# Weight units of 1 MiB fetched as two half transfers in a hybrid encoder layer on eight cores

### What does this kernel compute?

```python
def reference(x, mem, ...):
    h = x
    n = rmsnorm(h, g_mix); proj = n @ w_in                       # 2048 -> 3072
    u, v, xp = gelu(proj[..., :1024]), gelu(proj[..., 1024:2048]), proj[..., 2048:]
    ya = spatial_gating_unit(u, v, sgu_ln_g, sgu_ln_b, sgu_w, sgu_b)
    yb = multiscale_pool(xp, pool_w, pool_scale)
    h = h + concatenate([ya, yb], -1) @ w_out                    # 2048 -> 2048
    # cross-attention into 256 memory tokens, 4 heads of 512
    h = h + memory_cross_attention(h, mem, g_xattn, g_mem, w_q, w_kv, w_o)
    # PEER: 8 heads x top 16 of 128^2 experts, rows of two tables of 16384 x 2048 f32
    n = rmsnorm(h, g_peer)
    idx, gates = peer_retrieve(n, w_query, sub_keys)
    h = h + peer_experts(n, idx, gates, u_table, v_table)        # sum of g * v_e * gelu(u_e . n)
    return rmsnorm(h, g_final)                                   # (1, 512, 2048) float32
```

### What was edited?

Each unit is fetched by two transfers instead of one. The first brings blocks 0 and 1 of every partition, the second blocks 2 and 3: 4096 bytes per partition each, taken from the same host layout, so that the rows of one transfer lie 8192 bytes apart in device memory. Each half has its own set of 15 semaphores. TensorE waits for the first half ahead of block 0 and for the second ahead of block 2. The ring, the order of the units and the point at which a buffer is freed stay as they were.

```diff
-        w_landed = [sem(f"w_landed{n}") for n in range(RAW)]
+        w_landed = [[sem(f"w_landed{b}_{n}") for n in range(RAW)] for b in range(2)]
...
             def load_unit(u):
                 if u >= RAW:
                     sp.wait_ge(unit_done, u - RAW + 1)
-                sp.dma_start(w_raw[:, u % RAW].rearrange("p k n -> p (k n)"), wts[u]).then_inc(w_landed[u % RAW], 16)
+                for b in range(2):
+                    sp.dma_start(w_raw[:, u % RAW, 2 * b:2 * b + 2].rearrange("p k n -> p (k n)"),
+                                 wts[u][:, 2 * b * COLS:2 * (b + 1) * COLS]).then_inc(w_landed[b][u % RAW], 16)
...
-                pe.wait_ge(w_landed[s], 16 * (u // RAW + 1))
                 for n in range(BLOCK):
+                    if n % 2 == 0:
+                        pe.wait_ge(w_landed[n // 2][s], 16 * (u // RAW + 1))
                     k = BLOCK * j + n
                     w = w_raw[:, s, n]
```

### Where does the old version spend its time?

The page is one execution under the profiler, slowest core; times in us unless marked ns, Lnnn a source line. Parts: engine busy times, 40 slices in busy tenths (PEclk is TensorE's granted clock), DMA queues, the critical chain, the costliest instruction groups (busy, mean ns, idle before and its releaser), DMA issues.

```text
span 807.4 us, 4735 instructions; the slowest of 8 cores (802.4 to 807.4 us)
## 1 busy us (share of the span) xinstructions
PE 391.2 (48%) x1764; PEld 183.1 (23%) x1764; DVE 378.2 (47%) x466; ACT 78.0 (10%) x132; POOL 236.7 (29%) x137
## 2 busy tenths in 40 slices
PE   4999959787999999989663000000000000000025
PEld 1545424332466553334230000000000000000001
DVE  1011010121112110123569997777777777777774
ACT  0110100111221101013111110001000000000002
POOL 2100000000000000000745487867323456898000
PEclk9999978999999999999865555555555555555559
DMA  8999999999999999999999999999999999999992
GB/s 242 330 328 347 343 345 332 345 341 346 334 337 346 342 337 335 342 342 346 330 340 336 348 336 331 346 343 337 338 339 343 341 337 336 339 348 336 333 343 89
DMA packets 37481, 267.08 MB, mean 331 GB/s; under 512 B 4177, under 2 KB 4305, under 8 KB 5329
## 3 DMA queue, kind: packets, MB, share of 16 engines
q1 hardware_dynamic: 19026, 132.55, 48.6%
q0 software_dynamic: 18432, 134.23, 48.5%
HBM read 266.24 MB, written 0.52 MB: 330 GB/s over the span
## 4 chain that ended last, share of the span: by engine, by line
DMA 37%; DVE 29%; PE 22%; another core or an unknown queue 7%; issue 3%; POOL 1%; SPq 0%; ACT 0%; DVEq 0%; ACTq 0%; POOLq 0%
DMA w_raw<-weights 27%; DVE acc L692 17%; DVE raw_slots L673 9%; PE ps_g L768 7%; PE ps_g L754 6%; DMA z_slot<-peer_u,idx 6%; DMA raw_slots<-peer_u,idx 3%; PE ps_x L828 2%; PE ps_t L778 2%; PE ps_s L808 2%; PE ps_g L934 1%; DVE z_slot L673 1%; POOL raw_slots L277 1%; PE ps_s L863 0%
## 5 line engine op out<-in xcount | busy, mean ns | idle before, releaser
L928 PE MATMUL ps_g<-acc,cst 128*64 128x512 f32 x4 | 3.4, 1012 | 350.9 <-DVE acc L692 350.9
L768 PE MATMUL ps_g<-w_raw,op 128*64 128x512 f32 x512 | 125.7, 617 | 26.4 <-DMA w_raw<-weights 25.9
L673 DVE SCALAR_TENSOR_TENSOR raw_slots<-raw_slots,n 128x2048 f32<-128x2048 f32 x52 | 118.4, 2291 | 29.0 <-DMA raw_slots<-peer_u,idx 28.6
L692 DVE SCALAR_TENSOR_TENSOR acc<-raw_slots,coef,acc 128x2048 f32<-128x2048 f32 x49 | 115.2, 2351 | 35.2 <-DMA raw_slots<-peer_v,idx 34.8
L277 POOL DMA_INDIRECT z_slot<-peer_u,idx x12 | 17.1, 1423 | 365.4 <-DVE idx L588 360.1
L277 POOL DMA_INDIRECT raw_slots<-peer_v,idx x53 | 93.7, 1768 | 70.5 <-DVE acc L692 39.6
L277 POOL DMA_INDIRECT raw_slots<-peer_u,idx x52 | 95.8, 1842 | 47.6 <-issue 21.1
L928 PEld LDWEIGHTS ps_g<-acc,cst 128*64 128x64 f32 x4 | 0.7, 217 | 353.8 <-issue 353.8
L754 PE MATMUL ps_g<-w_raw,xg 128*128 128x512 f32 x128 | 59.1, 621 | 11.6 <-DMA w_raw<-weights 11.6
L768 PEld LDWEIGHTS ps_g<-w_raw,op 128*64 128x64 f32 x512 | 34.0, 139 | 87.0 <-issue 51.7
L467 DVE TENSOR_TENSOR h<-h,ps_t 128x256 f32<-128x256 f32 x8 | 3.4, 421 | 103.7 <-PE ps_t L778 103.7
(11 more groups left out here) (157 smaller groups left out, 362.8 us busy)
## 6 DMA issues: line engine op xcount, KB each, us to landing
w_raw<-weights SPq DMA_DIRECT2D x120, 1024.0 KB, 33.1
memf<-mem_f SPq DMA_DIRECT2D x1, 2048.0 KB, 36.4
x_fm<-x_win SPq DMA_DIRECT2D x4, 256.0 KB, 12.2
poolw<-pool_w SPq DMA_DIRECT2D x1, 1024.0 KB, 28.7
keyf<-keys SPq DMA_DIRECT2D x1, 1024.0 KB, 28.1
raw_slots<-peer_v,idx POOLq DMA_INDIRECT x53, 52.7
raw_slots<-peer_u,idx POOLq DMA_INDIRECT x52, 46.3
out<-acc SPq DMA_DIRECT2D x2, 256.0 KB, 3.3
```

What stands on the lines that cost most here:

```text
L673: dve.scalar_tensor_tensor(rows, rows, 1.0, n3[:, :], ALU.mult, ALU.mult, accum_out=dots[:, i, k:k + 1]).then_inc(dot_ok, 1)
L692: dve.scalar_tensor_tensor(acc[:, :], rows, coef[:, i, k:k + 1], acc[:, :], ALU.mult, ALU.add).then_inc(add_ok, 1)
L768: ins = pe.matmul(bank[half, :], a, w, start=j == 0 and n < 2, stop=last and n >= 2)
L928: pe.matmul(bank[c][0:TOK, :], fold_m, acc[:, c * COLS:(c + 1) * COLS], start=True, stop=False)
```

### What were the times without the change?

| | |
|---|---|
| median of 3 runs | 810.13 us (809.9 to 811.25) |
| profiled execution, its own time | 809.22 us |
| its span, slowest core (core 6) | 807.4 us |
| spans of the 8 cores | 802.4 to 807.4 us |
| busy share of the span | PE 48%, VectorE 47%, GpSimd 29%, ScalarE 10% |
| moved by the slowest core | 267.08 MB in 37481 packets, mean 331 GB/s |
| queue q1 (SyncE: weights, inputs) | 19026 packets, 132.55 MB, 48.6% of 16 engines' span |
| queue q0 (GpSimd: gathers) | 18432 packets, 134.23 MB, 48.5% |

### What was predicted before the run?

Data transfer into the core was taken as the bound: nothing removed from the path, 960 more rows per engine at 0 to 6 ns adding 0 to 6 us, taken as 2, for 812 us, range 807 to 827.

### Did it help?

Change in run time: +2.0%.

The changed kernel takes 826.07 us (825.33 to 826.65) against 810.01 us (808.81 to 811.25) of the kernel before in the same runs: ratio 1.0201, interval 1.0186 to 1.0216, so 16 us or 2.0% slower. All eight cores are slower alike, spans of 818.1 to 823.5 us against 802.4 to 807.4 us.

What follows compares the result with a forecast made beforehand.

Steps and rivals of the forecast that it cites:

- no change within 0.2%: Whole kernel: the outcome that the time stays within 0.2% of the kernel before; chance 0.46.
- slower (0.38): Whole kernel: the outcome that the changed kernel takes longer than the kernel before; chance 0.38.
- a price per row: Weight transfers: each smaller row costs an engine about 57 ns; in full 960 x 57 = 55 us, giving 865 us.
- The bound is the transfer of data: Whole kernel: transfer into the core sets the time, DMA share 1.00 at 339 to 341 GB/s while weights stream.
- TensorE's possible earlier start on half a unit: TensorE's weight waits: a unit usable half a transfer earlier removes nothing on the path, as all 267 MB must pass.
- SyncE has room for 120 more issues: SyncE's queue: an issue has a median of 2.55 us against some 3.1 us per 1 MiB, much of it waiting.
- a slack of 51 ns per row pair: DMA engines: 384 ns per 8 KiB row at 341 GB/s against 333 ns at 393 GB/s, hiding most row cost.
- dip to 251 GB/s: Landing of 640 KB of 1 and 2 KiB rows: 1.4 us missing over 24 rows per engine, about 57 ns each.
- No change in the last half, which only gathers: Last half of the kernel, only table rows gathered: the edit was to change nothing there.
- A third of the full price would be 828 us: Weight transfers: if a third of the 55 us for smaller rows were paid, the kernel would take 828 us.

### Why the prediction's range held and its time was 14 us short

The main cause: the 16 us come from the rows of the transfers, not from the second transfer or its semaphore. Two costs of nearly equal size add up. First, rows of 4096 bytes instead of 8192 bytes cost 7 us: with one transfer and one semaphore per unit, but 4096-byte rows in two contiguous blocks, the kernel took 817.3 us against 810.4 us before (ratio 1.0084). Second, all rows of one transfer beginning at the same residue, that is at the same distance from a multiple of 8192 bytes, cost 7 to 8 us more: the changed kernel took 826.1 us, with each half laid out contiguously it took 817.8 us, and with the part of a partition padded to 12288 bytes, which leaves a gap but lets rows begin at odd and even multiples of 4096 bytes, 819.0 us.

The prediction said 812 us in a range of 807 to 827 us, and gave no change within 0.2% a greater chance (0.46) than slower (0.38). The measured 826.1 us lie in the range by 0.9 us, and that was luck: the upper part of the range came from a price per row that the runs refute, and the second cost was not in the sum. Of the 14 us by which 812 us fell short, about 5 are the rows and about 8 the addresses. Point by point:

- **The bound is the transfer of data: right.** The DMA share is 1.00 before and after in the weight phase, while the rate falls from 340 to 330 GB/s; after 480 us both kernels gather at 339 to 340 GB/s. It fits that TensorE's possible earlier start on half a unit gave nothing.
- **SyncE has room for 120 more issues: right.** Two transfers with contiguous halves against one transfer with the same rows: 817.8 and 817.3 us.
- **A row costs 57 ns, of which a slack of 51 ns per row pair hides most, so 0 to 6 us, taken as 2: this term was mis-sized.** It measured 7 us of kernel time. The queue that SyncE's transfers go through was busy 11 to 12 us longer; the kernel lost less, in part because the DMA engines ended more evenly (2.8 us lost at the end with contiguous halves, 5.8 us before). That 6 and 7 us are close is chance, for neither half of the working holds. With 57 ns a row and 51 ns hidden once, rows of 2048 bytes, three more in place of each old one, would have cost 120 ns for each old row of an engine, 115 us in all; they cost 31 us, of which the queue's time is 26 us. That is 9 to 12 ns a row of the queue's time, a fifth to a sixth of the price, with no sign of a slack. The price came from a dip to 251 GB/s where small inputs land, but whole streams of 2048-byte rows ran at 318 to 321 GB/s, so that dip had something else in it, and no run shows what. The slack was the difference between an engine's row time at 341 GB/s and at the 393 GB/s of one window of 4 us. Two windows of 4 us, with their differences from the mean taken as a cost and as a slack, nearly cancelled.
  The Trainium skill's page "DMA: Bandwidth & Descriptors", section "Why small descriptors are slow (HBM only)", gives a fixed overhead of about 3 cycles for each packet inside a DMA engine; at the 850 MHz that the same page's section "Where 436 GB/s comes from" gives an estimate is 3.5 ns a row or 3.4 us for 960. The measured 9 to 12 ns is about three times that, so here it explains a part at most.
- **The addresses were left out of the sum.** The prediction counted rows and did not ask where they begin. With the rows of a transfer at one residue of 8192 bytes, the transfer time rises again (SyncE's queue busy for 408 us, against 404 us with contiguous halves, and 392 us before), and the DMA engines end unevenly: in the last 20 us of gathers the changed kernel loses 8.8 us, as a mean over the 16 engines, to engines that are through, with contiguous halves 2.8 us. Most of the transfer's part is lost early: as a mean of all cores 213 against 252 GB/s in the first 20 us, but 331 against 332 GB/s between 200 and 380 us. A single transfer of 4096-byte rows that keeps one residue for 1 MiB instead of 512 KB took 843.1 us, 4.2% over the kernel before, where the same transfer with contiguous rows cost 0.8%.
  The page "DMA: Bandwidth & Descriptors" of the Trainium skill, section "Latency and other measured facts", tells of reduced rates at row pitches of large powers of two (from 512 KiB) and of a pad of 4 KiB that restored the rate at a pitch of 4 MiB, and calls aliasing of memory channels an inference. Here a loss appears at a pitch of 8192 bytes with 4096-byte rows, and a pad of 4096 bytes takes most of it away. No trace here shows a memory channel, so that the two residues load two parts of the memory in turn is a possible reading and is not shown; nor does the trace name the DMA engine of a packet, so whether the late ones are always the same is open.
- **No change in the last half, which only gathers: right for the rate, wrong for the end.** From 480 us on the rate is the same, but the uneven end costs 3 us more than before (8.8 against 5.8 us), in transfers that the edit did not touch.
- **A third of the full price would be 828 us: near the measured time, for a wrong reason.** The row cost alone gives 817 us; a slower kernel would have been measured without the addresses too, with half the loss.

### What carries over to other kernels?

When the DMA share is 1.00, every added row costs: about 10 ns of an engine here. The second transfer itself was free; what cost time was that the split cut its rows in two. Keeping the rows whole is not enough either: two transfers of 64 partitions with whole rows took 991.1 us. Before splitting, ask where the rows of each part begin in memory: cutting a contiguous block by columns leaves each part reading at one residue, and laying the parts out contiguously on the host gave half of the loss back, with no change to the transfers' number or size. A short window that runs above or below the mean rate is by itself neither a slack nor a price; one run that changes the row length and keeps the number of transfers measures it.

### What was not expected of the hardware?

- Transfers to 64 partitions with rows of 8192 bytes ran at 230 GB/s with a DMA share of 1.02, against 340 GB/s for 128 partitions with the same rows; the kernel took 991.1 us. No run names the cause.
- The second transfer and 16 more completion writes per MiB cost no measurable time (817.8 against 817.3 us).
- One residue of 8192 bytes for 1 MiB at a time lowered the mean rate of the eight cores to 173 GB/s in the first 20 us and to 319 GB/s between 40 and 200 us (307 on the slowest core), against 245 and 333 GB/s for contiguous rows. Between 200 and 380 us it was 331 against 332 GB/s.
- Gathers that were not changed land unevenly behind such transfers: the engines lose 6.9 to 9.1 us in the last 24 us with the change and 5.7 to 9.7 us with one residue for 1 MiB, against 2.6 to 4.4 us with contiguous halves. How transfers that were over 300 us earlier reach so far no run shows.
